# Memory heads computed by head and query tile with the queries on the partitions, and some residual adds on GpSimd

### Which function is being tuned?

```python
def _mlstm_chunk(state, inp):
    c_mem, n_mem, m_prev = state
    q, k, v, log_i, log_f = inp        # k already scaled by dh ** -0.5
    b = jnp.cumsum(log_f, axis=-1)
    causal = jnp.tril(jnp.ones((L, L), dtype=bool))
    log_d = b[..., :, None] - b[..., None, :] + log_i[..., None, :]
    log_d = jnp.where(causal, log_d, -jnp.inf)
    log_prev = b + m_prev[..., None]
    m_t = jnp.maximum(log_prev, jnp.max(log_d, axis=-1))
    d = jnp.exp(log_d - m_t[..., None])
    w_prev = jnp.exp(log_prev - m_t)
    s = jnp.einsum('bhtd,bhsd->bhts', q, k) * d
    num = (w_prev[..., None] * jnp.einsum('bhvk,bhtk->bhtv', c_mem, q)
           + jnp.einsum('bhts,bhsv->bhtv', s, v))
    den = w_prev * jnp.einsum('bhk,bhtk->bht', n_mem, q) + jnp.sum(s, axis=-1)
    h = num / jnp.maximum(jnp.abs(den), jnp.exp(-m_t))[..., None]
...

def _ab_mixer(hn, w_in, ...):
    q, k, v, o, gi, gf, xb, gate = _split(hn @ w_in, AB_SPLITS)
    h_a = _mlstm(q, k, v, gi + ifb[:A_HEADS], gf + ifb[A_HEADS:])
...
    h_a = jax.nn.sigmoid(o.astype(f32)).reshape(hs) * h_a
    h_a = h_a * lax.rsqrt(jnp.mean(h_a * h_a, axis=-1, keepdims=True) + EPS)
    h_a = (h_a * mlstm_norm.astype(f32).reshape(A_HEADS, A_HEAD_DIM)).reshape(bsz, t_all, A_WIDTH)
    h_b = _rg_lru_branch(xb, gate, conv_w, conv_b, w_r, b_r, w_i, b_i, lam)
    y = jnp.concatenate([h_a, h_b], axis=-1).astype(hn.dtype)
    return y @ w_out

# second block, the layer ends
x = x + 0.5 * rms_norm(swiglu(rms_norm(x, nw[0]), ...), nw[1])
x = x + rms_norm(mixer(rms_norm(x, nw[2])), nw[3])
x = x + 0.5 * rms_norm(swiglu(rms_norm(x, nw[4]), ...), nw[5])
```

### Which lines change?

Both gates share one weight chunk: the input gates land on partitions 0 to 3, the forget gates on 32 to 35. The first evictions of value chunks stand inside the logarithm's steps, a ring of two tiles takes the place of eight, and each value tile is transposed while later value products run. The heads go in 20 units, of one head and one query tile each, in the order 3, 4, 2, 0, 1 of the tiles. The scores keep the keys on the partitions, but only 128 (or 16) queries are formed at a time; the values carry a column of ones, so that the value product gives the queries on the partitions and the row sum in its last column. Normalising is then a maximum and reciprocal on one column, a scaled copy on ScalarE, and a transpose back to features on the partitions. At the layer ends GpSimd makes the residual add of half tiles 0 to 5 (8 to 15 at the very last one, none at the first), VectorE only the scaled product ahead of it, and VectorE's and ScalarE's order there is changed to suit. The one chunk fewer moves the chunk count by one, to which two lines of a later stage are adapted.

The diff, cut to its core:

```diff
 
-    for name, count in (("xb", 8), ("gate", 8), ("qk", 16), ("gi", 1), ("gf", 1), ("v", 8),
+    for name, count in (("xb", 8), ("gate", 8), ("qk", 16), ("gif", 1), ("v", 8),
                         ("o", 8), ("out_lru", 8), ("out_mlstm", 8)):
...
             for a, b in ALONE:
-                if begin <= a and b <= end:
+                a, b = max(a, at), min(b, end)
+                if a < b:
                     fours(pool, a - at, lambda i, c: one(at, i, c))
                     for n in range(a, b):
                         one(n, 0, 0)
...
@@ -600,9 +603,9 @@
                     pe.wait_ge(prep_squared, 16 * w + m + 1)
                     mm(G[:, 4, half(h)], ones[:, :], PREP_SQ[m % 4], start=(k == 0),
                        stop=(k == DT - 1)).then_inc(wide_summed, 1)
-                    if m == 2:
+                    if m == 3:
                         half_sums_pe(pe, post, 1)
-                    if m == 4:
+                    if m == 5:
                         half_spread_pe(pe, post, 1)
...
+        BY_POOL = {name: [] if name == "final" else list(range(6)) if name in AFTER else list(range(8, 16))
+                   for name in CLOSES}
+
+        def count_of(name, m, by_pool):
+
+            at = sum(len(BY_POOL[k]) if by_pool else 16 - len(BY_POOL[k]) for k in CLOSES[:CLOSES.index(name)])
+            return at + sum((q in BY_POOL[name]) == by_pool for q in range(m + 1))
+
+        def wait_updated(eng, name, m):
+
+            if m in BY_POOL[name]:
+                eng.wait_ge(added_up, count_of(name, m, True))
+            else:
+                eng.wait_ge(updated, count_of(name, m, False))
+
+        def close_pool(pool, name):
+
+            r = resid(True)
+            for i, m in enumerate(BY_POOL[name]):
+                f, c = m % 8, half(m // 8)
+                pool.wait_ge(term_ready, count_of(name, m, True))
+                nc.gpsimd.tensor_tensor(r[f][:, c], r[f][:, c], SCR[:, 2, half(i % 2)], ALU.add).then_inc(added_up, 1)
...
             for m in range(4, 9):
                 tile_square(m)
             root(0)
-            tile_square(9)
             part(0)
-            tile_square(10)
-            part(1)
-            tile_square(11)
-            part(2)
-            part(3)
+            for m in range(1, 4):
+                tile_square(8 + m)
+                part(m)
+            part(4)
             root(1)
-            part(4)
             if name in AFTER:
                 split_high(act, n + 11, 0, 0)
             part(5)
...
@@ -828,6 +851,13 @@
                     stt(r[f][:, c], r[f][:, c], g[f], ps, ALU.mult, ALU.mult).then_inc(updated, 1)
                     dve.drain()
                     return
+                if m in BY_POOL[name]:
+                    i = BY_POOL[name].index(m)
+                    if i > 1:
+
+                        wait_updated(dve, name, BY_POOL[name][i - 2])
+                    stt(SCR[:, 2, half(i % 2)], y[:, f, c], g[f], ps, ALU.mult, ALU.mult).then_inc(term_ready, 1)
+                    return
...
@@ -850,22 +880,33 @@
             mean(0)
             add(8)
             root(0)
-            done(9)
-            add(9)
+            if name == "final":
+                done(9)
             update(0)
-            done(10)
-            add(10)
+            if name != "final":
+                done(9)
             update(1)
             low(0)
+            done(10)
+            update(2)
+            low(1)
             done(11)
+            add(9)
+            update(3)
+            low(2)
+            add(10)
+            update(4)
+            low(3)
             add(11)
-            for m in range(2, 16):
+            update(5)
+            low(4)
+            mean(1)
+            update(6)
+            low(5)
+            root(1)
+            for m in range(7, 16):
                 update(m)
                 low(m - 1)
-                if m == 3:
-                    mean(1)
-                if m == 4:
-                    root(1)
             dve.drain()
             low(15)
             dve.drain()
...
-        def log1p(dve, out, e, z, w):
+        def log1p(dve, out, e, z, w, between=None):
             ts(z, e, 2.0, None, ALU.add)
             dve.drain()
             nc.vector.reciprocal(w, z)
             dve.drain()
+            if between:
+                between(0)
...
             for k in (13, 11, 9, 7, 5, 3):
                 stt(out, out, 1.0 / k, w, ALU.add, ALU.mult)
                 dve.drain()
+                if between and k == 9:
+                    between(1)
             stt(out, out, 1.0, z, ALU.add, ALU.mult)
             dve.drain()
...
+        VW = A_DIM + 1
+        MVT = AR[:, 19 * T1:19 * T1 + 4 * A_HEADS * VW].rearrange("p (j h m) -> p j h m", h=A_HEADS, m=VW)
+        MVT_REST = AR[:, 8 * T1:8 * T1 + A_HEADS * VW].rearrange("p (h m) -> p h m", m=VW)
+        MV = [area(27 + i, 1)[:, 0, :] for i in range(2)]
+        GI, RE, RBS, RL, EMR = (area(i, 1)[0:A_HEADS, 0, :] for i in (29, 31, 34, 10, 33))
+        GX, FE, FZ, FW, FL, FB = (area(i, 1)[F_ROW:F_ROW + A_HEADS, 0, :] for i in (30, 31, 32, 33, 10, 34))
+        NMR = ACC[0:A_HEADS, :]
+        ACOL = SM[:, 0:8 * N_TT]
+        DM, PM = ([area(a + i, 1)[:, 0, 0:512] for i in range(2)] for a in (29, 31))
+        HO = [AR[:, 33 * T1 + 264 * i:33 * T1 + 264 * i + A_DIM] for i in range(2)]
+        FLOOR = [SM[:, 48 + i:49 + i] for i in range(2)]
+        ML_UNITS = [(h, i) for h in range(A_HEADS) for i in (3, 4, 2, 0, 1)]
+        N_UNITS = len(ML_UNITS)
+        def decay_col(h, j, r=P):
+            return ACOL[0:r, 8 * j + h:8 * j + h + 1]
+        def v_rows(h, j):
+            return MVT[:, j, h, :] if j < 4 else MVT_REST[0:META, h, :]
+        def mlstm_pe(pe):
+            product(pe, CHUNKS["gif"], 1, YH, YL, follow=True)
+            def turned(f):
+                pe.wait_ge(psum_free, CHUNKS["v"] + f + 1 + 4)
                 if f >= 2:
+                    pe.wait_ge(st["ml_vc"], f - 1)
                 bank = 2048 + 1024 * (f % 2)
                 last = None
                 for j in range(N_TT):
                     last = nc.tensor.transpose(GF[0:tail(j), bank + P * j:bank + P * j + P],
+                                               MV[f % 2][:, P * j:P * j + tail(j)], ident[:, :])
+                last.then_inc(st["ml_vt"], 1)
             for f in range(DT):
+                product(pe, CHUNKS["v"] + f, 1, YH, YL, follow=True)
+                if f == 1:
+                    pe.wait_ge(st["lru_sg"], DT)
+                if 0 < f < DT - 1:
+                    turned(f - 1)
             pe.wait_ge(st["ml_m"], 1)
+            pe.wait_ge(st["ml_em"], 1)
+            pe.wait_ge(st["ml_vc"], DT - 2)
             last = None
             for j in range(N_TT):
+                for c, row in enumerate((GI, EMR)):
+                    last = nc.tensor.transpose(G[0:tail(j), 7, 64 + 8 * j + 4 * c:64 + 8 * j + 4 * c + 4],
+                                               row[:, P * j:P * j + tail(j)], ident[0:A_HEADS, 0:A_HEADS])
             last.then_inc(st["ml_tr"], 1)
+            turned(DT - 2)
             pe.wait_ge(st["ml_col"], 1)
+            turned(DT - 1)
+            def spread_rows(n):
+                h, i = ML_UNITS[n]
+                w = tail(i)
+                if n >= 2:
+                    pe.wait_ge(st["ml_d"], n - 1)
+                for c in ([0, w] if i else [w]):
+                    mm(G[:, 2 + n % 2, c:c + w], ident[0:A_HEADS, h:h + 1].broadcast_to([A_HEADS, P]),
+                       NMR[:, P * i:P * i + w], start=True, stop=(c == 0))
+                mm(G[:, 2 + n % 2, w:2 * w], ident_b[:, :], mask_gb[:, 0:w], start=False,
+                   stop=True).then_inc(st["ml_bc"], 1)
+            def scores(n):
+                h, i = ML_UNITS[n]
+                w = tail(i)
+                if n >= 2:
+                    pe.wait_ge(st["ml_p"], n - 1)
+                for j in range(i + 1):
+                    r = tail(j)
+                    for e in range(2):
+                        last = mm(G[0:r, n % 2, w * j:w * j + w], MK[:, 2 * h + e, P * j:P * j + r],
+                                  MQ[:, 2 * h + e, P * i:P * i + w], start=(e == 0), stop=(e == 1))
+                last.then_inc(st["ml_s"], 1)
+            def values(n):
+                h, i = ML_UNITS[n]
+                w = tail(i)
+                pe.wait_ge(st["ml_p"], n + 1)
+                if n >= 2:
+                    pe.wait_ge(st["ml_o"], n - 1)
+                for j in range(i + 1):
+                    last = mm(G[0:w, 4 + n % 2, 0:VW], PM[n % 2][0:tail(j), w * j:w * j + w], v_rows(h, j),
+                              start=(j == 0), stop=(j == i))
+                last.then_inc(st["ml_pv"], 1)
+            def back(n):
+                w = tail(ML_UNITS[n][1])
+                pe.wait_ge(st["ml_o"], n + 1)
+                if n >= 2:
+                    pe.wait_ge(st["ml_h"], n - 1)
+                for e in range(2):
```

(209 more changed lines are left out.)

64 lines of the change are left out of this document (4 added, 60 removed).

### What does the profiler show before the change?

The page is one execution under the profiler, slowest core; times in us unless marked ns, Lnnn a source line. Parts: engine busy times, 40 slices in busy tenths (PEclk is TensorE's granted clock), DMA queues, the critical chain, the costliest instruction groups (busy, mean ns, idle before and its releaser), DMA issues.

```text
span 3915.5 us, 55013 instructions
## 1 busy us (share of the span) xinstructions
PE 3713.5 (95%) x20819; PEld 3158.9 (81%) x20819; DVE 1818.4 (46%) x2349; ACT 1259.7 (32%) x2090; POOL 1337.0 (34%) x547
## 2 busy tenths in 40 slices
PE   8988899999998899999999999999999987899998
PEld 8985799999985688888887788888888866578886
DVE  3752234446354544442336642325232589654224
ACT  3632232223134322232223442224222433643222
POOL 3330134444320344534443134443444300033443
PEclk9998899999997899999999999999999999999999
DMA  4220122222210122222222022222222212022222
GB/s 146 77 71 16 44 71 81 92 92 87 82 60 1 59 97 92 98 80 95 93 97 92 28 70 92 97 93 89 93 96 92 90 66 73 4 92 81 93 96 81
DMA packets 86570, 307.96 MB, mean 79 GB/s; under 512 B 9584, under 2 KB 11888, under 8 KB 86256
## 3 DMA queue, kind: packets, MB, share of 16 engines
q1 hardware_dynamic: 85968, 304.28, 22.5%
q10 hardware_dynamic: 416, 1.05, 0.1%
HBM read 303.19 MB, written 2.10 MB: 78 GB/s over the span
## 4 chain that ended last, share of the span: by engine, by line
PE 82%; DVE 12%; DVEq 2%; ACT 2%; issue 1%; ACTq 0%; DMA 0%; SPq 0%
PE psum L372 65%; PE psum L583 5%; DVE y_space L2501 2%; PE psum L621 1%; DVE arena L2523 1%; PE psum L1343 1%; PE psum L1330 1%; PE psum L601 1%; PE psum L1584 1%; DVE arena L1215 1%; DVE w_lo L2506 1%; DVE psum L833 1%; PE psum L1897 1%; DVE arena L1246 1%; DVE resid L835 1%
## 5 line engine op out<-in xcount | busy, mean ns | idle before, releaser
L337 POOL TENSOR_TENSOR w_lo<-w_raw,w_hi 128x1024 fp32r<-128x1024 f32 (+2 forms) x484 | 1207.3, 2495 | 2292.1 <-ACT w_hi L328 2292.1
L328 ACT ACTIVATE w_hi<-w_raw 128x1024 fp32r<-128x1024 f32 (+2 forms) x508 | 534.5, 1052 | 1869.7 <-PE psum L372 1858.3
L372 PE MATMUL psum<-x_hi,w_hi 128*128 128x512 f32 (+1 forms) x2744 | 908.7, 360 | 34.4 <-DVE w_lo L2506 31.5
L372 PE MATMUL psum<-x_lo,w_hi 128*128 128x512 f32 (+1 forms) x2744 | 905.1, 358 | 0.0
L372 PE MATMUL psum<-x_hi,w_lo 128*128 128x512 f32 (+1 forms) x2744 | 900.9, 357 | 0.0
L372 PE MATMUL psum<-y_hi,w_hi 128*128 128x264 f32 (+1 forms) x2288 | 637.2, 329 | 27.1 <-DVE arena L404 10.5
L372 PE MATMUL psum<-y_lo,w_hi 128*128 128x264 f32 (+1 forms) x2288 | 638.0, 329 | 0.0
L372 PE MATMUL psum<-y_hi,w_lo 128*128 128x264 f32 (+1 forms) x2288 | 635.7, 328 | 0.0
L372 PEld LDWEIGHTS psum<-x_hi,w_hi 128*128 128x128 f32 x2744 | 488.6, 189 | 124.4 <-DVE w_lo L2506 37.7
L372 PEld LDWEIGHTS psum<-x_lo,w_hi 128*128 128x128 f32 x2744 | 486.4, 189 | 78.7 <-issue 1.4
L372 PEld LDWEIGHTS psum<-x_hi,w_lo 128*128 128x128 f32 x2744 | 487.0, 189 | 76.7
(11 more groups left out here) (466 smaller groups left out, 4379.6 us busy)
## 6 DMA issues: line engine op xcount, KB each, us to landing
w_raw<-in_weights SPq DMA_DIRECT2D x567, 512.0 KB, 3.2
resid<-in_xT SPq DMA_DIRECT2D x8, 264.0 KB, 7.6
out_dram<-resid SPq DMA_DIRECT2D x16, 128.0 KB, 1.7
arena<-in_lru_w SPq DMA_DIRECT2D x1, 1024.0 KB, 10.0
rope_sb<-in_rope SPq DMA_DIRECT2D x1, 528.0 KB, 11.5
mats<-in_mats SPq DMA_DIRECT2D x1, 512.0 KB, 10.5
rope_sb<-in_rope ACTq DMA_DIRECT2D x1, 512.0 KB, 4.0
y_space<-in_pool_inv ACTq DMA_DIRECT2D x1, 512.0 KB, 4.6
```

The costliest lines, as they stand in the source:

```text
L328: nc.scalar.activation(weight_parts(n, i, c)[0][:, 0:w], RAW[:, (n + c) % 4, 0:w], ACT.Copy).then_inc(high_ready, 1)
L337: nc.gpsimd.tensor_tensor(wl[:, 0:w], RAW[:, (n + c) % 4, 0:w], wh[:, 0:w], ALU.subtract).then_inc(low_ready, 1)
L372: last = mm(o[:, a, :], wt[:, k * P:k * P + P], x[:, k, a * (w // banks):(a + 1) * (w // banks)], start=(k == 0 and p == 0), stop=(k == kt ...
```

### What were the times without the change?

| what | value |
|---|---|
| time, median of three (lowest to highest) | 3918.37 us (3915.37 to 3923.37) |
| the profiled execution: time, span | 3917.34 us, 3915.5 us |
| TensorE matmul, busy | 3713.5 us (95%) |
| VectorE, ScalarE, GpSimd, busy | 1818.4 us (46%), 1259.7 us (32%), 1337.0 us (34%) |
| chain that ended last, share of TensorE, VectorE, ScalarE | 82%, 12%, 2% |
| granted TensorE clock, whole span | 0.969 |
| granted TensorE clock, 200 to 300, 300 to 400, 400 to 500 us | 0.95, 0.79, 0.89 |
| HBM read | 303.19 MB, 78 GB/s over the span |

### What was expected?

TensorE was taken to be bound by waits for VectorE and ScalarE in the memory heads, and by VectorE's pace at layer ends. Gains 6.0 + 8.8 + 35 + 2.5 + 6 = 58 us gave 3860 us, range 3838 to 3882.

### What happened to the run time?

Run time went down by 1.7%.

The changed kernel takes 3857.61 us (median of four executions, 3843.45 to 3858.93) against 3920.36 us for the kernel before beside it: a ratio of 0.9833, 95% interval 0.9807 to 0.9859. The prediction was 3860 us, 3838 to 3882.

What follows compares the result with a forecast made beforehand.

Steps and rivals of the forecast that it cites:

- TensorE does not run at its rate in the heads, it waits: Memory heads: TensorE ends last but waits in turn for VectorE and ScalarE; the change was to give 35 us.
- the new heads at 81 us of matmul records: Memory heads: new work priced by recorded durations at 20.2 us per head, 81 us for four heads.
- The price per matmul: Memory heads: 295 ns per full score matmul, 260 ns per narrow one, 405 ns per value matmul, from recorded durations.
- 7 us of waits stay between the units: Memory heads: 7 us for waits between units, making 88 us for the heads instead of 123.1 us.
- Gates: Ahead of the heads: one gate chunk fewer saves 6.0 us and the stall before the first value eviction 8.8 us.
- Clock after the heads: Products after the heads: denser heads give back about 2.5 us; 46 matmuls took 8.28 us, against 125 ns each before.
- Layer ends: Six layer ends: TensorE waits 27.4 us for low parts; moving some adds off VectorE removes perhaps 6 us.
- the step over GpSimd: Layer ends: GpSimd adds a hop to each tile's chain, which holds the gain to perhaps 6 us.

### Why the prediction came out right, and which of its terms did not

**The main cause.** The kernel got 62.75 us faster (3920.36 to 3857.61), and about 40 us of it lie in the memory heads, which went from 123.1 to 83.4 us because TensorE, with the scores of the next unit formed ahead of this unit's values, no longer waits in them: 25.6 us of idle time are gone, and with them more than half of what a slow clock cost. The work stayed: busy time times granted clock, an estimate of the work at the full clock, is 75.1 us before and 73.3 us after. Of the 39.8 us, 25.6 are idle time, 1.8 work, and the other 12.4 the clock, which rose from 0.77 to 0.88. The rest of the gain lies ahead of the heads (10.7 us) and at the layer ends (14.6 us in the first trace, 20.7 in the second). Putting back one short wait per unit (scores directly before values, same matmuls) brought 12.3 us of idle time, a clock of 0.63 and heads of 130.0 us; covering those waits with 40 matmuls of zeros gave a clock of 0.90 and heads of 99.3 us. In the kernel before, 53 matmuls of zeros in its waits made the whole kernel 12.3 us faster (3904.62 against 3916.93) and raised the clock of its heads from 0.77 to 0.87. That waits lower the clock is thus shown in both kernels.

They are not all that lowers it. In the changed kernel TensorE never waits in the heads, and yet two traces read 0.88 and 0.84 there. In the first one the clock falls to 0.50 at 329 us and again at 349 us, with TensorE busy all the time; each time the ten score matmuls with only 16 queries had just run. In the kernel with its waits covered (the clock of 0.90) it falls behind the same ten matmuls in every head. Whether these narrow matmuls are the cause was not tested.

**TensorE does not run at its rate in the heads, it waits: right.** The prediction priced the new heads at 81 us of matmul records and 7 us of waits; 83.4 us were measured. The sum is near by luck. The work is 73 us, the waits are nil, and the remaining 10 us are clock: 5.2 of them fall in the first 10.4 us of the heads, where it reads 0.50 (the level of 1.2 GHz) after TensorE stood still for 1.8 us and then ran 1.9 us of transposes; the rest follow right behind and in the later falls told above. The price per matmul was no duration of one either: each of these matmuls leaves two records that overlap (160 records of 297 ns for the 80 full score matmuls), and the prediction counted one of them. At the full clock eight full score matmuls took 1.89 us (236 ns each, priced at 295) and four full value matmuls 1.93 us (482 ns each, priced at 405): one price too high, the other too low. The step that failed is that 7 us of waits stay between the units; the clock inside the heads, worth 12.4 us of gain, was no term of the sum. The Trainium skill, "TensorE: Matmul & The Clock Gate", section "A second HAM failure mode: psum-queue depth-cycling", says that short frequent idle times between groups of matmuls make the clock swing between its two levels and that throughput suffers; the kernel with scores directly before values, waits of at most 0.9 us and a clock of 0.63 agrees: in steps of 2 us its clock stands at 0.50 for long stretches and at 1.00 between them.

**Gates: 14.8 us forecast, 10.7 measured.** The prediction took 6.0 us for one gate chunk fewer and 8.8 us for a stall in which TensorE waited for VectorE to evict the first value product. The chunk is right: 48 matmuls take 6.12 us where 96 took 11.99. That the stall goes was right for the first two evictions, but the step left out the third: VectorE makes it after the logarithm and a scan, and the transpose of that value tile waits 4.8 us for it. A wait moved.

**Clock after the heads: 2.5 us forecast, 1.4 measured** for the products that follow the heads (75.4 to 74.0 us), the clock there going from 0.91 to 0.93.

**Layer ends: 6 us forecast, 14.6 and 20.7 measured in two traces.** This is the term that was mis-sized most. The prediction had the step over GpSimd, one engine more in the chain of each tile, eat most of what moving the residual adds off VectorE gains. GpSimd is slower: its adds at the layer ends, beside VectorE's scaled product and VectorE's own add, in the changed kernel's groups by form:

```profile
L865 DVE TENSOR_TENSOR resid<-resid,psum 128x256 f32<-128x256 f32 x58 | 24.5, 422 | 4.7 <-issue 0.4
...
L859 DVE SCALAR_TENSOR_TENSOR arena<-arena,vecs_sb,psum 128x256 f32<-128x256 f32 x38 | 18.0, 477 | 11.3 <-PE psum L578 8.5 <-POOL resid L724 1.4
```

```profile
L724 POOL TENSOR_TENSOR resid<-resid,arena 128x256 f32<-128x256 f32 x38 | 30.8, 817 | 107.5 <-DVE arena L859 107.5
```

817 ns against 422 ns for one add. The Trainium skill, "GPSIMD Engine Reference", section "4.1 Engine selection", puts two-input elementwise work there at about twice VectorE's time; the trace agrees. The extra step costs something: ScalarE, which makes the high part of each tile, waited 29.6 us in all for GpSimd's adds, but VectorE only 1.4 us. VectorE is the engine that paces these ends, and it loses the add and its share of the drains. TensorE's waits for low parts, the last piece VectorE makes of each half tile for the next layer, fell from 27.4 to 15.5 us, and the end of the kernel after the last normalising's reciprocal from 14.1 to 9.6 us, which the prediction had not priced. With the new order but all adds on VectorE the layer ends took 2214.9 us in its one trace, against 2222.2 before and 2201.3 to 2207.8 in four traces with the adds on GpSimd: the order, which the prediction did not count either, gives some 7 us, the adds 7 to 14.

**Unchanged stages: 0 forecast, 5.2 us lost in the first trace.** The code is the same; the stage from the heads' normalising to the end of the first block's second mixer took 841.7 us before, and 846.9 and 837.0 us in two traces of the changed kernel, at granted clocks of 0.94, 0.94 and 0.95. It is scatter between executions: over all eight traces, of both kernels and their variants, this stage took 836.8 to 849.3 us.

The errors cancel: -4.1 on the gates, +4.8 on the heads, -1.1 after them, +8.6 on the layer ends, -5.2 in unchanged stages are +3.0 us in all: 61.0 us of span against 58.3 forecast, the gates' start 0.25 us later included.

### What carries over to other kernels?

When TensorE waits often for short times, count its idle time and look at the granted clock of that stretch: busy time times clock tells whether a rewrite changes the work or only the waiting, and here the clock that came back was worth half as much as the idle time itself, and the clock lost in one trace nearly three times as much, where many short waits were put back. One unit of lookahead, scores of the next unit ahead of the values of this one, was worth 47 us of heads in the trace of the slowest execution without it, and 22 to 35 us of median. A slower engine can take work off a pacing engine with gain, if it stands idle at that moment (GpSimd stood idle 107.5 us in all waiting for the products that it was to add); and when an eviction is moved forward past a serial chain, look for the next eviction that is still behind it.

### What did the runs show that was not expected?

More work made the kernel before faster: with 53 matmuls of zeros over the heads it took 12.3 us less, and its executions then lay within 2.5 us instead of 13.5 us (3910.70 to 3924.23).

Waits of at most 0.9 us, 12.3 us in all, cost 34.4 us of clock in one trace (130.04 - 83.35 - 12.3), nearly three times themselves; and the executions of that kernel, with scores directly before values, differed by 27.8 us. What sets the clock in one execution rather than another was not tried.

Executions of the changed kernel differ by up to 16 us (3842.74 to 3858.93), so that single terms below some 10 us are read from the stretches of the traces, not from the medians.
